# A mixture of experts in tiles by group: four experts run on a tile of tokens, their results added up in PSUM

## The edit

Tokens are put in tiles of 128 by their group, 7 tiles in layer 0 and 5 in layer 1 (4 for the groups, and 3 or 1 for groups with more tokens). A slot is one expert of a group on one tile, four slots a tile, 28 and 20 in all; slots 16 and on take gathered weights. Rows are gathered, split and turned once a tile. The gate multiplies the hidden rows, so that the four downs of a tile add up in the same PSUM banks, and one row a token is stored and gathered back. The turn of the hidden rows moves into the matmuls of the next slot's gates and ups. Routing finds the group's tiles first and the two experts behind the row gathers.

```diff
-SLOTS = (23, 19)
-OVER = (7, 3)
+TILES = (7, 5)
+OVER = tuple(n - N_GROUP for n in TILES)
+SLOTS = tuple(n * IN_GROUP for n in TILES)
...
 TensorE, gates_and_ups(s):
+                        if i == 4:
+                            if s:
+                                turn_hidden(s - 1)
+                            else:
+                                tell_gates()
 TensorE, downs(s):
-                        mm(psum[:, 5 + c, :], ut_all[:, at_, :], dn_raw[:, at_, 0, c * 512:(c + 1) * 512], True, False)
+                        mm(psum[:, 5 + c, :], ut_all[:, at_, :], dn_raw[:, at_, 0, c * 512:(c + 1) * 512], first, False)
...
-                for s in range(slots + 1):
-                    if s < slots:
-                        gates_and_ups(s)
-                    if s == 0:
-                        turn_rows(1)
-                    if s:
-                        turn_hidden(s - 1)
-                    if s + 2 < slots:
-                        turn_rows(s + 2)
+                for s in range(slots):
+                    gates_and_ups(s)
+                    if s % IN_GROUP == 1 and s // IN_GROUP + 1 < TILES[layer]:
+                        turn_rows(s // IN_GROUP + 1)
                     if s:
                         downs(s - 1)
-                idle(7, 8)
+                turn_hidden(slots - 1)
+                downs(slots - 1)
+
+                idle(7, 12)
 ScalarE:
+                def keep_rows(t):
+                    e.wait_ge(*multiplied.at("d", layer, IN_GROUP * t + IN_GROUP - 1))
+                    if t >= 2:
+                        e.wait_ge(*y_kept[t % 2].at(layer, t - 2))
+                    e.activation(y_row[t % 2][:], psum[:, 5:7, :].rearrange("p b c -> p (b c)"), ACT.Copy).then_inc(
+                        *copied.on("y", layer, t))
...
+                    if c == 1 and t + 1 < TILES[layer]:
+                        rows_high(t + 1)
                     if s + 2 < slots:
-                        rows_high(s + 2)
                         round_expert("g", layer, s + 2)
+                        round_expert("u", layer, s + 2)
+                    if s and c == 0:
+                        keep_rows(t - 1)
+                    round_expert("d", layer, s)
+                    e.wait_ge(*turned.at("hid", layer, s))
...
-                for i in range(T):
-                    e.wait_ge(*in_both[i].at(layer, 1))
-                    e.activation(both[:, 2 * i, :], both[:, 2 * i, :], ACT.Copy,
-                                 scale=gate_w[:, 0, i:i + 1]).then_inc(*copied.on("both", layer, i))
 VectorE:
-                        e.scalar_tensor_tensor(out=o, in0=o, scalar=0.5, in1=psum[:, 2 + s % 2, UC:2 * UC],
-                                               op0=ALU.mult, op1=ALU.mult).then_inc(*shaped.on("hid", layer, s))
+                    e.scalar_tensor_tensor(out=o, in0=o, scalar=gate_rows[:, s:s + 1], in1=psum[:, 2 + s % 2, UC:2 * UC],
+                                           op0=ALU.mult, op1=ALU.mult).then_inc(*shaped.on("hid", layer, s))
...
                 for i in range(T):
-                    e.wait_ge(*copied.at("both", layer, i))
-                    e.scalar_tensor_tensor(out=both[:, 2 * i, :], in0=both[:, 2 * i + 1, :],
-                                           scalar=gate_w[:, 1, i:i + 1], in1=both[:, 2 * i, :], op0=ALU.mult,
-                                           op1=ALU.add).then_inc(*shaped.on("both", layer, i))
-                    if i:
-                        add_tile(i - 1)
-                add_tile(T - 1)
+                    add_tile(i)
 GpSimd:
-                    if s + 3 < slots:
-                        e.wait_ge(*turned.at("row", layer, s))
-                        gather_rows(s + 3)
+                    t = s // IN_GROUP
+                    if s % IN_GROUP == 0 and t + 3 < TILES[layer]:
+                        e.wait_ge(*turned.at("row", layer, t))
+                        gather_rows(t + 3)
...
                 for i in range(T):
-                    for j in range(2):
-                        e.indirect_dma_start(both[:, 2 * i + j, :], None, y_dram[layer],
-                                             bass.IndirectOffsetOnAxis(ap=row_at[:, j * T + i:j * T + i + 1], axis=0)
-                                             ).then_inc(*in_both[i].on(layer, j))
+                    e.indirect_dma_start(y_tok[:, i, :], None, y_dram[layer],
+                                         bass.IndirectOffsetOnAxis(ap=row_at[:, i:i + 1], axis=0)).then_inc(
+                        *in_y_tok[i].on(layer))
```

More of the change, by code:

```diff
@@ L567, in build, with routing @@
                ("v", 8, 1): 5}
-        def routing(T, slots, over):
+        def routing(T, over):
             views, first = {}, 0
@@ L576, in routing @@
                     ("d1", T, 16), ("at1", T, 16), ("least1", T, 1), ("one", 2 * T, 16), ("m2", T, 1), ("least2", T, 1),
[L577 to L581, removed]
+                    ("dm", T, 1), ("ex", T, 1), ("den", T, 1), ("gate", 2 * T, 1), ("part", 2 * T, 16), ("all16", T, 16),
+                    ("mine4", T, 4), ("ov", 4, 1), ("low", 4, 4), ("before", 4, 1), ("upto", 4, 1), ("shift", 4, 1),
+                    ("base4", T, 4), ("far", T, 4), ("row", T, 4), ("at_row", T, 4), ("pos", T, 1), ("half", T, 1),
+                    ("tile", T, 1), ("line", T, 1), ("is_tile", T, 8), ("who", over, 4), ("over", over, 1),
+                    ("base", over, 1), ("experts", over, 4)):
                 ap = steps_room[:, first:first + rows_ * wide]
-                views[name] = ap if wide == 1 or rows_ == 1 else ap.rearrange("p (i c) -> p i c", c=wide)
+                views[name] = ap if wide == 1 else ap.rearrange("p (i c) -> p i c", c=wide)
                 first += rows_ * wide
-            assert first <= 1848, first
+            assert first <= 1792, first
             return views
-        ROUTE = [routing(4, SLOTS[0], OVER[0]), routing(2, SLOTS[1], OVER[1])]
+        ROUTE = [routing(4, OVER[0]), routing(2, OVER[1])]
         def split_slot(g):
@@ L1147, in moe @@
+                mm(psum[:, 4, 0:4 * T], cst[:, C_BEFORE:C_BEFORE + P], flat2(one4), True, False)
+                for i in range(T):
+                    d = mm(psum[:, 4, 4 * (i + 1):4 * (T + 1)].rearrange("p (i c) -> p i c", c=4), mean,
+                           spread(one4[:, i, :], 1, [P, T - i, 4]), False, i == T - 1)
+                d.then_inc(*turned.on("ranks", layer))
                 idle(7, 6)
                 e.wait_ge(*routed.at("told", layer))
-                wide = slots + slots % 2
@@ L1151, in moe @@
-                for i in range(2 * T):
-                    d = mm(psum[:, 4, 0:wide], is_row[:, i, :], told_room[:, i * wide:(i + 1) * wide], i == 0, i == 2 * T - 1)
+                for i in range(T):
+                    d = mm(psum[:, 4, 0:8], is_row[:, i, :], told_room[:, 8 * i:8 * i + 8], i == 0, i == T - 1)
                 d.then_inc(*turned.on("tokens", layer))
-                freed[4] = freed[5] = [(routed, ("tokens", layer))]
-                idle(7, 4)
-                def turn_rows(s):
+                freed[4] = [(routed, ("tokens", layer))]
@@ L1159, in turn_rows, with tell_gates @@
+                idle(7, 6)
+                def tell_gates():
+                    claim(5)
+                    e.wait_ge(*routed.at("gates", layer))
+                    for i in range(T):
+                        d = mm(psum[:, 5, 0:slots], plain(is_row[:, i, :]), gate_told[:, i, 0:slots], i == 0, i == T - 1)
+                    d.then_inc(*turned.on("gates", layer))
+                    freed[5] = [(routed, ("all", layer))]
+                def turn_rows(t):
                     claim(0)
                     claim(1)
-                    e.wait_ge(*in_h_row[s % 3].at(layer, s))
+                    e.wait_ge(*in_h_row[t % 3].at(layer, t))
@@ L1194, in downs @@
                 def downs(s):
-                    at_ = s % 2
-                    claim(5)
-                    claim(6)
+                    at_, first, last = s % 2, s % IN_GROUP == 0, s % IN_GROUP == IN_GROUP - 1
+                    if first:
+                        claim(5)
+                        claim(6)
                     e.wait_ge(*(in_down_over if s >= N_EXP else in_down)[at_].at(layer, s))
@@ new lines, in moe @@
+                rows_high(0)
+                e.wait_ge(*routed.at("all", layer))
+                for s in range(slots):
+                    t, c = s // IN_GROUP, s % IN_GROUP
+                    e.wait_ge(*multiplied.at("gu", layer, s))
+                    e.activation(tmp[:, s % 2, 0:UC], psum[:, 2 + s % 2, 0:UC], ACT.Tanh, scale=0.5).then_inc(
+                        *copied.on("tanh", layer, s))
+                    if c == 1 and t + 1 < TILES[layer]:
+                        rows_high(t + 1)
@@ L1777, in store @@
                         *copied.on("out", i))
-                for i in range(T):
-                    e.wait_ge(*in_both[i].at(layer, 1))
```

(147 more changed lines are left out.)

227 lines of the change are left out of this document (92 added, 135 removed).

## The program it belongs to

```python
def hier_moe(h, w_rg, b_rg, w_re, b_re, w_gate, w_up, w_down):   # 16 experts, D 1024, D_EXPERT 256
    g_logits = (hf @ w_rg).astype(jnp.float32) + b_rg
    g_prob = jax.nn.softmax(g_logits, axis=-1)
    g_sel = jnp.argmax(g_logits, axis=-1)
    g_w = jnp.take_along_axis(g_prob, g_sel[:, None], axis=-1)
    e_logits = ((hf @ w_re).astype(jnp.float32) + b_re).reshape(n, N_EXPERT_GROUPS, EXPERTS_PER_GROUP)
    e_in = jnp.take_along_axis(e_logits, g_sel[:, None, None], axis=1)[:, 0]
    top_v, top_i = lax.top_k(e_in, TOPK_IN_GROUP)
    e_w = jax.nn.softmax(top_v, axis=-1) * g_w
    expert_id = g_sel[:, None] * EXPERTS_PER_GROUP + top_i
    gates = jnp.sum(jax.nn.one_hot(expert_id, N_EXPERTS) * e_w[..., None], axis=1)
    a = jnp.einsum('nd,edf->nef', hf, w_gate)
    b = jnp.einsum('nd,edf->nef', hf, w_up)
    hid = jax.nn.silu(a) * b * gates[..., None]
    return jnp.einsum('nef,efd->nd', hid, w_down).reshape(shp)
```

## The kernel as it stood

| what | value |
|---|---|
| median time of 3 runs | 1648.8 us (1648.47 to 1655.24) |
| span of the profiled execution | 1650.3 us |
| TensorE matmul busy | 1508.9 us (91%) |
| VectorE busy | 1239.3 us (75%) |
| ScalarE busy | 867.1 us (53%) |
| GpSimd busy | 226.0 us (14%) |
| bytes moved | 425.00 MB, mean 258 GB/s |
| chain that ended last | TensorE 66%, VectorE 15%, DMA 9%, ScalarE 6% |

### One profiled run, no edit

The page is one execution under the profiler, slowest core; times in us unless marked ns, Lnnn a source line. Parts: engine busy times, 40 slices in busy tenths (PEclk is TensorE's granted clock), DMA queues, the critical chain, the costliest instruction groups (busy, mean ns, idle before and its releaser), DMA issues.

```text
span 1650.3 us, 24315 instructions
## 1 busy us (share of the span) xinstructions
PE 1508.9 (91%) x9872; PEld 1280.3 (78%) x9872; DVE 1239.3 (75%) x1845; ACT 867.1 (53%) x1194; POOL 226.0 (14%) x203
## 2 busy tenths in 40 slices
PE   2999989999999998999999899999879779799986
PEld 2889888999998977899998477767568547577764
DVE  4868898888877865899986578877468783688862
ACT  2537536445444642544545467766434474477752
POOL 5050010000005000000002310034111202210121
PEclk7899999999999999999999999999969999999998
DMA  9854497999964448588880499999657421799973
GB/s 321 279 171 138 153 327 269 324 316 319 307 200 135 148 141 297 183 283 294 282 293 26 179 357 422 423 375 400 250 193 252 157 102 54 268 402 422 420 281 140
DMA packets 191871, 425.00 MB, mean 258 GB/s; under 512 B 8344, under 2 KB 136784, under 8 KB 175504
## 3 DMA queue, kind: packets, MB, share of 16 engines
q1 hardware_dynamic: 170688, 334.53, 56.8%
q0 software_dynamic: 13824, 63.62, 10.3%
q10 hardware_dynamic: 7248, 25.30, 3.8%
HBM read 397.20 MB, written 26.21 MB: 257 GB/s over the span
## 4 chain that ended last, share of the span: by engine, by line
PE 66%; DVE 15%; DMA 9%; ACT 6%; issue 3%; POOL 1%; SPq 0%; POOLq 0%; ACTq 0%; DVEq 0%
PE psum L700 62%; DVE acc L1956 4%; DVE w_lo L1933 3%; DMA h_row<-h_rows,token_at 3%; PE psum L1163 2%; DMA raw<-in_w_ada 1%; DMA dn_raw<-in_moe_wd 1%; DVE gu_lo L1968 1%; ACT att_room L1866 1%; ACT w_hi L1431 1%; DVE steps_room L2028 1%; DVE tmp L1989 1%; DMA both<-y_rows,row_at 1%; ACT gu_hi L1445 1%; DVE x L2440 1%
## 5 line engine op out<-in xcount | busy, mean ns | idle before, releaser
L1933 DVE TENSOR_TENSOR w_lo<-raw,w_hi 128x1024 fp32r<-128x1024 f32 x250 | 304.5, 1260 | 75.7 <-ACT w_hi L1431 75.5
L700 PE MATMUL psum<-h_lo,w_hi 128*128 128x256 f32 (+1 forms) x1280 | 341.3, 290 | 0.0
L700 PE MATMUL psum<-h_hi,w_lo 128*128 128x256 f32 (+1 forms) x1280 | 341.1, 289 | 0.2 <-DVE w_lo L1933 0.2
L1431 ACT ACTIVATE w_hi<-raw 128x2048 fp32r<-128x2048 f32 x125 | 238.7, 1911 | 101.4 <-DMA raw<-in_w_up 50.4
L700 PE MATMUL psum<-h_hi,w_hi 128*128 128x256 f32 (+1 forms) x1280 | 264.2, 299 | 9.3 <-DVE tmp L2170 5.7
L1956 DVE SCALAR_TENSOR_TENSOR acc<-raw,cond,acc 128x1024 f32<-128x1024 f32 x196 | 258.3, 1325 | 11.4 <-DMA raw<-in_w_ada 6.8
L700 PEld LDWEIGHTS psum<-h_lo,w_hi 128*128 128x128 f32 x1280 | 250.8, 196 | 1.5
L700 PEld LDWEIGHTS psum<-h_hi,w_lo 128*128 128x128 f32 x1280 | 250.5, 196 | 1.8 <-DVE w_lo L1933 0.5
L700 PEld LDWEIGHTS psum<-h_hi,w_hi 128*128 128x128 f32 x1280 | 200.0, 197 | 32.1 <-issue 17.4
L1968 DVE TENSOR_TENSOR gu_lo<-raw,gu_hi 128x1024 fp32r<-128x1024 f32 x160 | 188.5, 1221 | 28.1 <-ACT gu_hi L1445 28.1
L1445 ACT ACTIVATE gu_hi<-raw 128x2048 fp32r<-128x2048 f32 x84 | 159.9, 1905 | 0.0
(11 more groups left out here) (264 smaller groups left out, 2687.5 us busy)
## 6 DMA issues: line engine op xcount, KB each, us to landing
raw<-in_w_ada SPq DMA_DIRECT2D x48, 1024.0 KB, 6.9
raw<-in_w_mod SPq DMA_DIRECT2D x48, 1024.0 KB, 5.7
raw<-in_w_in SPq DMA_DIRECT2D x34, 1024.0 KB, 5.4
raw<-in_w_up SPq DMA_DIRECT2D x32, 1024.0 KB, 6.0
raw<-in_w_down SPq DMA_DIRECT2D x32, 1024.0 KB, 5.9
raw<-in_moe_wg SPq DMA_DIRECT2D x32, 1024.0 KB, 11.3
raw<-in_moe_wu SPq DMA_DIRECT2D x32, 1024.0 KB, 10.3
dn_raw<-in_moe_wd SPq DMA_DIRECT2D x32, 1024.0 KB, 9.8
```

The lines of the kernel that those rows point to most:

```text
L700: return e.matmul(o, lhs, rhs, start=start, stop=stop, skip_group_check=True)
L1431: e.activation(flat_unit(w_hi[:, split_slot(u)]), raw[:, slot, :], ACT.Copy).then_inc(*w_rounded.on(u))
L1933: e.tensor_tensor(flat_unit(w_lo[:, split_slot(u), k]), raw[:, slot, part], plain(flat_unit(w_hi[:, split_slot(u), k])), ALU.subtract).the ...
```

## Measured

New time over old: 0.9903, so faster.

The changed kernel takes 1634.35 us (median of 4 runs, 1632.65 to 1636.77) against 1648.85 us: 14.5 us less, ratio 0.9903 with a 95% interval of 0.9883 to 0.9924. The profiled execution has a span of 1635.0 us against 1650.3 us. First the page: busy time and share of the span by engine, then bytes and the chain.

A forecast was written before the change was run, and what follows sets the result against it. TensorE was taken to pace the first nine slots and transfers to end last in slots with gathered weights. Slots +12 - 11, behind the slots -17, routing -6: -22, so 1627 us, range 1608 to 1647.

The forecast's parts named there:

- A pace of about 9.0 us on TensorE: Expert slots of both layers: a slot costs 8.6 + 1.13/4, about 9.0 us on TensorE, and row gathers leave the chain.
- the 1.13 us between two blocks of matmuls: Layer 0 slots before: gap between 8.57 us matmul blocks, said to hold the turn of token rows, needed once in four slots.
- 9.3 us for slots with gathered weights: Expert slots with gathered weights: estimated at 9.3 us each after the change, 12 of them in layer 0.
- The strongest rival: Gathered weights keep landing late; 16 such slots keep 11.9 us, ending at about 1669 us; slower had chance 0.08.
- 11.9 us a slot in the seven slots with gathered weights before: Layer 0 before: seven slots with gathered weights take 83 us, 11.9 us each, with transfers ending last.
- the first nine slots only: Expert layers before: TensorE's pace, one block starting 9.70 us after another, was said to hold for these slots alone.
- +12 and -11 us: Slots: layer 0 256 us against 244, +12; layer 1 182 us against about 193, -11.
- 5.5 us a tile of 128 tokens: Behind the slots: scale, weighted add, add to x and square pass one after another, 5.5 us a tile.
- 3 us a tile: Behind the slots: estimated saving per tile without scale and weighted add, and with half the gathers.
- -12 us forecast: Behind the slots of layer 0: total saving estimated from 3 us less a tile.
- its -5 us: Behind the slots of layer 1: total saving estimated from 3 us less a tile.
- Some 3 us a layer from shorter routing: Routing ahead of the first gather: some -3 us a layer, -6 in the sum, since filler matmuls hold part of it.

## Looking back

### Why the prediction held for the direction and the pace of a slot, and missed behind the slots

The forecast was 22 us less, 1627 us; 14.5 us less were measured, 1634.35 us. The main cause of that outcome: the expert slots, which the change rebuilt, came out almost even, and the gain was made around them. In the traces the slots are 2.3 us shorter in sum (+13.8 in layer 0, -16.1 in layer 1), the stretches behind them 10.1 us and the routing 3.6 us; the stretches that the change does not touch moved by +0.7.

Why the slots came out even, from the two traces and from the kernel before without its stalls (without the stores of result rows, and without the row gathers of the slots with gathered weights, 16 and on):

- The turn (transposition) of rows on TensorE once in four slots lowers the pace from 9.70 to 9.06 us: 42 x 0.64 = 26.9 us less.
- Stalls are gone: 18.4 us less. In the kernel before GpSimd issued the row gather of a slot from 16 on behind gathers of weights that wait for a buffer; where that ended the chain, it landed 9 to 12 us after its issue and held up the turn and ScalarE behind it, and so the next weights and the next gather. With the row gathers of slots 16 and on left out of the kernel before, all those slots ran at 9.70 us and it took 16.2 us less.
- Starts and ends of the stages are shorter by 4.1 and 7.3 us: 257.4 - 28 x 9.06 = 3.7 against 7.8, and 183.5 - 20 x 9.06 = 2.3 against 9.6. In part that is the start: from the first slot's gates to the third's it is 18.6 and 17.5 us, against 22.1 in both layers before.
- Six more slots cost 6 x 9.06 = 54.4 us and take back nearly all of it. No run changed the number of slots alone; this term is the pace times the count.

Point by point:

- A pace of about 9.0 us on TensorE, with row gathers off the chain: it held, 9.06 us, but not by its working. It took the 1.13 us between two blocks of matmuls as the turn of rows and quartered all of it, which makes 8.9 and not 9.0. The turn of rows is 0.90 of it; 0.23 is the turn of the hidden rows, which stays in every slot: 8.61 + 0.23 + 0.89 / 4 = 9.06. That the rounding went the right way was luck.
- 9.3 us for slots with gathered weights: they ran at the common pace, and TensorE was busy for 83.00 us of a window of 83 us among them. The strongest rival, that gathered weights go on landing late and end the run near 1669 us, did not come about: their median landing fell from between 8.8 and 9.4 us to between 7.3 and 8.6 us.
- 11.9 us a slot in the seven slots with gathered weights before: too high as a slot price, since the 83 us that it was read from held the end of the stage as well. Nor did the pace of 9.70 us hold for the first nine slots only, as the prediction had it: most later slots start 9.6 to 10.1 us apart, and the stalls are single steps, in layer 0 one of 15.6 us ahead of those 83 us and two of 11.4 and 10.8 us in them. The changes were forecast as +12 and -11 us and measured as +13.8 and -16.1; layer 1's start and end had not been in the sum of before. That layer 0 came within 2 us is partly luck: gathered slots were priced 12 x 0.24 = 2.9 us too high, and the start and end of the stage, 3.7 us, were not counted.
- Behind the slots the prediction read 5.5 us a tile of 128 tokens as a chain of scale, weighted add, add and square, and took 3 us a tile off for the first two. This step failed, in layer 0: -12 us forecast, -4.9 measured. These 7 us are as much as the gap between 22 and 15, because the other misses (+1.8 and -5.1 in the slots, +2.3 in routing, +0.7 elsewhere, -0.2 behind layer 1) nearly cancel, which is luck. ScalarE and VectorE did work one after another, but TensorE needed the 5.5 us as well, in the kernel before:

```profile
1212.13 1.95 PE L1236 MATMUL psum<-cst,both 128*128 128x128 f32 x8
...
1214.15 3.58 PE L700 MATMUL psum<-cst,tmp 128*128 128x1 f32 x16
...
1217.59 1.95 PE L1236 MATMUL psum<-cst,both 128*128 128x128 f32 x8
```

  A turn of 1.95 us and a sum of squares (for the next norm) of 3.58 us fill the 5.46 us from one turn to the next. With scale and weighted add gone, turn and sum stay at 5.02 us a tile. They are this long because the granted clock is at the lower of its two levels (1.2 GHz) there in both kernels, first before, then after; the third line is eight passes of such a sum, for an earlier norm of the kernel before, at a granted clock of 1.00 (899 to 910 us). In the first two lines the clock is the number before the DMA share:

```profile
1202.00:1227.00 25.00, 21.66 (x96) 20.00 (x96) 12.48 (x37) 9.00 (x9) 1.87 (x2) 0.50 0.71 254
1214.00:1231.00 17.00, 16.86 (x80) 16.78 (x80) 5.16 (x20) 4.45 (x4) 0.00 (x0) 0.50 0.67 242
906.45 1.05 PE L700 MATMUL psum<-cst,tmp 128*128 128x1 f32 x8 [0.20 <-POOL tmp L2531]
```

  Before, the clock fell while TensorE stood idle for 7 us ahead of the first tile; after, while it stood idle for 3.8 us behind the turns of the first two. At 1.00 (950 to 953 us of the kernel before) eight turns take 1.05 us, so I estimate turn and sum at 1.05 + 2 x 1.05 = 3.15 us a tile there, not far from the 2.5 us that the forecast left; no run kept the clock up, so this is not shown. With half of each sum left out of the changed kernel the stretch fell from 33.9 to 28.8 us. What was gained came ahead of the first tile: its add starts 12.6 us after the last down instead of 17.0, and then behind VectorE's split of the next layer's weights, which neither kernel moves. Layer 1 has no sums there, and its -5 us came as -5.2; its turns ran at a granted clock of 1.00 (1624 to 1630 us) instead of 0.50 (1637 to 1643 us before), TensorE being busy with filler, matmuls that nothing reads, right up to them.
- Some 3 us a layer from shorter routing: -2.4 in layer 0. In layer 1 -1.3 only, as the wait moved: the token lists were ready at 1421.1 us, the first gather started at 1424.0, when the store of the rows it reads had landed. The chain of the changed kernel has that store instead of VectorE's list:

```profile
1414.90 8.37 DMA h_rows<-tmp
...
1424.01 4.27 DMA h_row<-h_rows,token_at
```

- Nothing was forecast for attention, which took 2.5 us more. That is not clear of scatter: against 177.1 us before and 179.6 after, the same attention took 177.6 to 179.6 us in the traces of the six kernels built to test this account.

### What to carry to other kernels

Where a fixed number of padded tiles replaces finer ones, price the extra tiles at the new pace first: here six of them cost 54 us, more than the 45 us that a 7% faster slot and the end of all stalls had saved. When operations on two engines seem to form a serial chain, add up the third engine's work in the same period, at the clock granted there, before counting what their removal brings: here TensorE's turn and sum took 5.0 us a tile at a granted clock of 0.50, and 4.9 us came back where 12 were counted on. And a queue served in order ties an early, cheap gather to a late, expensive one: leaving out few transfers (5 MiB) that stood behind late ones brought 16 us, leaving out more (13.5 MiB) that mostly stood elsewhere 6 us.

### What the runs showed of the hardware

- A matmul of one column is not cheap: 16 of them, each with new 128 x 128 weights, took 3.4 to 3.6 us at a granted clock of 0.50, 0.22 us each, half of a piece of 512 columns at that clock (spacing 0.43 us, 943 to 945 us of the changed kernel). At 1.00 it is 0.12 against 0.23 us. The weights set the price: in the kernel before the 16 weight loads alone fill 3.49 us of the 3.58.
- With 0.75 MiB a slot written in addition by the changed kernel, the bytes that the change had taken away, the DMA engines moved 411 GB/s over 236 us at a share of 1.00, and the kernel before had run at 379 GB/s with a share of 0.95 for 87 us while TensorE kept its pace. The Trainium skill (DMA: Bandwidth & Descriptors, "Where 436 GB/s comes from") puts the ceiling of the SBUF ports at 435 GB/s; this run stayed below it.
